# Values and forget logits ahead of queries and keys in the input projection of the last attention layer

### Which function is being tuned?

```python
def fox_attention(u, w_in, b_f, q_norm_g, k_norm_g, w_out):
    bn, sn, _ = u.shape
    proj = u @ w_in
    q, k, v, g, fl = jnp.split(proj, [D_MODEL, 2 * D_MODEL, 3 * D_MODEL, 4 * D_MODEL], axis=-1)
    q = rms_norm(q.reshape(bn, sn, FOX_HEADS, FOX_HD), q_norm_g).transpose(0, 2, 1, 3) * (FOX_HD ** -0.5)
    k = rms_norm(k.reshape(bn, sn, FOX_HEADS, FOX_HD), k_norm_g).transpose(0, 2, 1, 3)
    v = v.reshape(bn, sn, FOX_HEADS, FOX_HD).transpose(0, 2, 1, 3)
    log_f = jax.nn.log_sigmoid((fl + b_f).astype(jnp.float32))
    f_cum = jnp.cumsum(log_f, axis=1).transpose(0, 2, 1)
    ...
```

### What was edited?

The chunks of the stage are loaded in another order: first half of the values, forget logits, second half of the values, then queries and keys. The products, the copies and the splits follow that order on every engine. The value tiles have eight PSUM banks in place of four and are copied out one by one; the first ones wait only for their own row tile of the input. The forget logits use bank 0 in place of 6. Helpers `part_rows` and `values_out` hold the loops that stood in place before.

```diff
--- before.py
+++ after.py
@@ -2763,6 +2763,9 @@
 
 FT = 2 * DK
 FH = 16
+FOX_ORDER = (9, 10, 8, 11, 12, 0, 1, 2, 3, 4, 5, 6, 7)
+FOX_QK = 5
+FOX_LAST = len(FOX_ORDER) - 1
 
 
 def fox_in_tensor(k, pe):
@@ -2774,57 +2777,78 @@
             pe.wait_ge(*k.after("fox root", m - 2))
         pe.matmul(k.PS[:, 4 + m % 2, :], const(k, "pairs"), k.FX[:, m % 2, :], start=True, stop=True).then_inc(
             *k.T.step("fox sums", m))
+
+    def value_part(half, q, t):
+        pair = k.WH[k.W_AT[c + 3 * half + q]], k.WL[k.W_AT[c + 3 * half + q]]
+        mm = part_rows(k, pe, half, t, q, 4 * half + t, k.XH, k.XL, pair)
+        if q:
+            mm.then_inc(*k.T.step("fox v done", half, t))
+        elif half and t == XT - 1:
+            mm.then_inc(*k.T.step("used", c + 3))
+
+    for q in range(2):
+        chunk_pair(k, pe, c + q)
+        for t in range(XT - 1):
+            pe.wait_ge(*k.after("u lo", 2, t, 0))
+            value_part(0, q, t)
+    pe.wait_ge(*k.after("u lo", 2, XT - 1, 0))
+    pe.wait_ge(*k.after("u lo", 2, XT - 1, DK // 2))
+    for q in range(2):
+        value_part(0, q, XT - 1)
+    k.T.mark("used", c)
+    k.T.mark("used", c + 1)
+
+    wh, wl = chunk_pair(k, pe, c + 2)
+    pe.wait_ge(*k.after("fox v", 0, 0))
+    for f in range(DK):
+        w = slice(f * 16, f * 16 + 16)
+        mm = products(pe, k.PS[0:16, 0, :], wh[:, w], wl[:, w], k.XH[:, f, 0:SEQ], k.XL[:, f, 0:SEQ], f == 0, f == DK - 1)
+    mm.then_inc(*k.T.step("used", c + 2))
+    k.T.mark("fox f")
+
+    for q in range(2):
+        chunk_pair(k, pe, c + 3 + q)
+        for t in range(XT):
+            value_part(1, q, t)
+    k.T.mark("used", c + 4)
+
     for m in range(FT):
-        wh, wl = chunk_pair(k, pe, c + m // 2)
+        wh, wl = chunk_pair(k, pe, c + FOX_QK + m // 2)
         if m >= 4:
             pe.wait_ge(*k.after("fox qk", m - 4))
+        elif m:
+            pe.wait_ge(*k.after("fox v", 0, m))
+        else:
+            pe.wait_ge(*k.after("forget logits"))
         for f in range(DK):
-            if m == 0:
-                unit_columns(k, pe, 2, f)
             w = slice(((m % 2) * DK + f) * P, ((m % 2) * DK + f + 1) * P)
             mm = products(pe, k.PS[:, m % 4, :], wh[:, w], wl[:, w], k.XH[:, f, 0:SEQ], k.XL[:, f, 0:SEQ], f == 0, f == DK - 1)
         mm.then_inc(*k.T.step("fox", m))
         if m % 2:
-            k.T.mark("used", c + m // 2)
+            k.T.mark("used", c + FOX_QK + m // 2)
         if m:
+            if m <= 2:
+                pe.wait_ge(*k.after("fox v", 1, m - 1))
             sums(m - 1)
     sums(FT - 1)
-    wh, wl = chunk_pair(k, pe, c + 8)
-    for f in range(DK):
-        w = slice(f * 16, f * 16 + 16)
-        mm = products(pe, k.PS[0:16, 6, :], wh[:, w], wl[:, w], k.XH[:, f, 0:SEQ], k.XL[:, f, 0:SEQ], f == 0, f == DK - 1)
-    mm.then_inc(*k.T.step("used", c + 8))
-    k.T.mark("fox f")
-    for half in range(2):
-        for q in range(2):
-            wh, wl = chunk_pair(k, pe, c + 9 + 2 * half + q)
-            for t in range(XT):
-                if q == 0:
-                    pe.wait_ge(*(k.after("fox v", 0, t) if half else k.after("fox qk", FT - 4 + t)))
-                for f in range(4):
-                    w = slice(f * HALF, f * HALF + HALF)
-                    mm = products(pe, k.PS[:, t, :], k.XH[:, 4 * q + f, t * P:(t + 1) * P],
-                                  k.XL[:, 4 * q + f, t * P:(t + 1) * P], wh[:, w], wl[:, w], q == 0 and f == 0, q == 1 and f == 3)
-            mm.then_inc(*k.T.step("used", c + 9 + 2 * half + q))
-        k.T.mark("fox v done", half)
 
 
 def fox_in_scalar(k, act):
     c = k.FIRST[("fox_in",)]
-    split_high(k, act, c + LOOK)
-    for m in range(FT):
-        act.wait_ge(*k.after("fox", m))
-        if m % 2:
-            split_high(k, act, c + m // 2 + LOOK)
-        if m >= 2:
-            act.wait_ge(*k.after("fox qk", m - 2))
-        act.activation(k.FX[:, m % 2, :], k.PS[:, m % 4, :], ACT.Square).then_inc(*k.A.step("fox squares", m))
-        act.wait_ge(*k.after("fox sums", m))
-        act.activation(k.FX[:, m % 2, :], k.PS[:, 4 + m % 2, :], ACT.Sqrt, scale=1.0 / FOX_HD, bias=const(k, "eps")).then_inc(
-            *k.A.step("fox root", m))
-    split_high(k, act, c + 9)
+
+    def values_out(half, t):
+        act.wait_ge(*k.after("fox v done", half, t))
+        act.activation(k.FV[:, t, half * HALF:(half + 1) * HALF], k.PS[:, 4 * half + t, :], ACT.Copy).then_inc(*k.A.step("fox v", half, t))
+
+    split_high(k, act, c + 2)
+    values_out(0, 0)
+    values_out(0, 1)
+    values_out(0, 2)
+    split_high(k, act, c + 3)
+    values_out(0, 3)
+    split_high(k, act, c + 4)
     log_sigmoid_scalar(k, act, k.FL[:, 1, :], "fox")
-    split_high(k, act, c + 10)
+    split_high(k, act, c + 5)
     act.wait_ge(*k.after("forget"))
     high(k, act, k.FLR[:, :], k.FLZ[:, :], "forget blank")
     act.wait_ge(*k.A.now())
@@ -2837,12 +2861,19 @@
     high(k, act, k.FLR[64:80, :], k.FL[:, 1, :], "forget part", 2)
     act.wait_ge(*k.after("picks"))
     high(k, act, k.SEL[:, :], k.FX[:, 1, 0:FH], "fox pick")
-    for half in range(2):
-        if half:
-            split_high(k, act, c + 12)
-        act.wait_ge(*k.after("fox v done", half))
-        for t in range(XT):
-            act.activation(k.FV[:, t, half * HALF:(half + 1) * HALF], k.PS[:, t, :], ACT.Copy).then_inc(*k.A.step("fox v", half, t))
+    split_high(k, act, c + 6)
+    for t in range(XT):
+        values_out(1, t)
+    for m in range(FT):
+        act.wait_ge(*k.after("fox", m))
+        if m % 2:
+            split_high(k, act, min(c + FOX_QK + m // 2 + LOOK, c + FOX_LAST))
+        if m >= 2:
+            act.wait_ge(*k.after("fox qk", m - 2))
+        act.activation(k.FX[:, m % 2, :], k.PS[:, m % 4, :], ACT.Square).then_inc(*k.A.step("fox squares", m))
+        act.wait_ge(*k.after("fox sums", m))
+        act.activation(k.FX[:, m % 2, :], k.PS[:, 4 + m % 2, :], ACT.Sqrt, scale=1.0 / FOX_HD, bias=const(k, "eps")).then_inc(
+            *k.A.step("fox root", m))
 
 
 def fox_in_vector(k, dve):
@@ -2852,25 +2883,16 @@
         dve.wait_ge(*V.now())
         f(*a, **b).then_inc(*V.step())
     c = k.FIRST[("fox_in",)]
-    split_low(k, dve, c + LOOK)
+    split_low(k, dve, c + 2)
     finish_rows(k, dve, 1)
     do(dve.tensor_scalar, k.GQ8[:, :], param(k, "foxq"), FOX_HD ** -0.5, None, ALU.mult)
-    dve.wait_ge(*V.now())
-    for m in range(FT):
-        if m % 2:
-            split_low(k, dve, c + m // 2 + LOOK)
-        dve.wait_ge(*k.after("fox root", m))
-        do(dve.reciprocal, k.FX[:, m % 2, :], k.FX[:, m % 2, :])
-        dst = k.FQ[:, m, :] if m < DK else k.FK[:, m - DK, :]
-        do(dve.scalar_tensor_tensor, out=dst, in0=k.PS[:, m % 4, :], scalar=k.GQ8[:, :] if m < DK else param(k, "foxk"),
-           in1=k.FX[:, m % 2, :], op0=ALU.mult, op1=ALU.mult)
-        V.mark("fox qk", m)
-    split_low(k, dve, c + 9)
+    split_low(k, dve, c + 4)
     dve.wait_ge(*k.after("fox f"))
     x, e, z, q = k.FL[:, 0, :], k.FL[:, 1, :], k.FX[0:16, 0, :], k.FX[0:16, 1, :]
-    do(dve.tensor_scalar, x, k.PS[0:16, 6, :], param(k, "bf", rows=16), None, ALU.add)
+    do(dve.tensor_scalar, x, k.PS[0:16, 0, :], param(k, "bf", rows=16), None, ALU.add)
+    V.mark("forget logits")
     log_sigmoid_vector(k, dve, x, e, z, q, "fox")
-    split_low(k, dve, c + 10)
+    split_low(k, dve, c + 5)
     do(dve.memset, z, 1.0)
     do(dve.tensor_tensor_scan, e, z, x, 0.0, ALU.mult, ALU.add)
     do(dve.tensor_scalar, x, e, -1.0, None, ALU.mult)
@@ -2885,7 +2907,17 @@
     dve.wait_ge(*k.after("forget part", 1))
     do(dve.tensor_tensor, e, e, k.FXR[0:16, 0, :].bitcast(F32), ALU.subtract)
     V.mark("forget rest", 1)
-    split_low(k, dve, c + 12)
+    split_low(k, dve, c + 6)
+    dve.wait_ge(*V.now())
+    for m in range(FT):
+        if m % 2:
+            split_low(k, dve, min(c + FOX_QK + m // 2 + LOOK, c + FOX_LAST))
+        dve.wait_ge(*k.after("fox root", m))
+        do(dve.reciprocal, k.FX[:, m % 2, :], k.FX[:, m % 2, :])
+        dst = k.FQ[:, m, :] if m < DK else k.FK[:, m - DK, :]
+        do(dve.scalar_tensor_tensor, out=dst, in0=k.PS[:, m % 4, :], scalar=k.GQ8[:, :] if m < DK else param(k, "foxk"),
+           in1=k.FX[:, m % 2, :], op0=ALU.mult, op1=ALU.mult)
+        V.mark("fox qk", m)
 
 
 
@@ -3282,6 +3314,8 @@
             new = [new[i] for i in EVEN_ORDER]
         if st[0] == "latent":
             new = [new[i] for i in LATENT_ORDER]
+        if st[0] == "fox_in":
+            new = [new[i] for i in FOX_ORDER]
         if st[0] in ("even_out", "fox_out", "mlp"):
             new[-3], new[-2] = new[-2], new[-3]
         out += new
```

### What does the profiler show before the change?

One profiled execution on the slowest core, in us unless ns is written; L12 is line 12 of the kernel. 1 busy time (PEld: TensorE's weight loads), 2 busy tenths in 40 slices (PEclk: granted clock), 3 DMA queues, 4 the chain that ended last, 5 costly groups with the idle time before them and its releaser, 6 DMA issues.

```text
span 2516.9 us, 27896 instructions
## 1 busy us (share of the span) xinstructions
PE 2273.0 (90%) x10800; PEld 1578.8 (63%) x10800; DVE 1244.3 (49%) x1835; ACT 782.9 (31%) x1367; POOL 126.3 (5%) x154
## 2 busy tenths in 40 slices
PE   5899996988989999699779999999978888999997
PEld 5533334876843333467557888877657766788886
DVE  5411115556641111587466456568737845633455
ACT  4211113455201111463134223234326633422321
POOL 1111110000011111000000000000000000000000
PEclk9999997999879999899689999999989989999999
DMA  7889977210879996812013344322100031322320
GB/s 274 321 340 385 400 289 281 81 51 1 317 281 376 384 385 244 319 65 98 17 50 129 131 151 151 116 84 85 67 17 1 1 134 67 117 79 98 117 76 34
DMA packets 90851, 416.22 MB, mean 165 GB/s; under 512 B 16600, under 2 KB 16960, under 8 KB 51408
## 3 DMA queue, kind: packets, MB, share of 16 engines
q1 hardware_dynamic: 71024, 373.26, 38.7%
q0 software_dynamic: 19696, 41.17, 4.5%
HBM read 516.34 MB, written 31.98 MB: 218 GB/s over the span
## 4 chain that ended last, share of the span: by engine, by line
PE 75%; DVE 16%; ACT 4%; DMA 2%; issue 2%; POOL 0%; DVEq 0%; ACTq 0%; POOLq 0%
PE psum L109 15%; PE psum L111 15%; PE psum L110 15%; PE psum L875 14%; PE psum L898 7%; DVE w_low L316 2%; PE psum L865 2%; ACT w_high L292 1%; DVE w_low L1039 1%; DVE rg_in L2373 1%; PE psum L588 1%; DVE gla_head L2373 1%; DMA rows<-in_rows 1%; PE psum L885 1%; PE psum L2775 1%
## 5 line engine op out<-in xcount | busy, mean ns | idle before, releaser
L316 DVE TENSOR_TENSOR w_low<-raw,w_high 128x2048 fp32r<-128x2048 f32 (+2 forms) x110 | 245.5, 2238 | 246.8 <-ACT w_high L292 232.3
L109 PE MATMUL psum<-x_high,w_high 128*128 128x512 f32 x848 | 347.9, 410 | 18.4 <-DVE x_low L1039 10.2
L110 PE MATMUL psum<-x_high,w_low 128*128 128x512 f32 x848 | 339.1, 400 | 0.0
L111 PE MATMUL psum<-x_low,w_high 128*128 128x512 f32 x848 | 337.5, 398 | 0.0
L292 ACT ACTIVATE w_high<-raw 128x2048 fp32r<-128x2048 f32 (+2 forms) x110 | 204.7, 1870 | 293.5 <-PE psum L111 277.8
L109 PEld LDWEIGHTS psum<-x_high,w_high 128*128 128x128 f32 x848 | 160.3, 189 | 66.0 <-ACT u_tile L1827 7.7
L111 PE MATMUL psum<-w_low,mlp_high 128*128 128x512 f32 x512 | 201.7, 394 | 0.0
L110 PE MATMUL psum<-w_high,mlp_low 128*128 128x512 f32 x512 | 200.7, 392 | 0.0
L109 PE MATMUL psum<-w_high,mlp_high 128*128 128x512 f32 x512 | 199.1, 389 | 1.3 <-DVE mlp_low L1039 1.3
L110 PEld LDWEIGHTS psum<-x_high,w_low 128*128 128x128 f32 x848 | 160.3, 189 | 43.8 <-issue 6.4
L111 PEld LDWEIGHTS psum<-x_low,w_high 128*128 128x128 f32 x848 | 160.3, 189 | 39.1 <-issue 0.8
(11 more groups left out here) (553 smaller groups left out, 4022.8 us busy)
## 6 DMA issues: line engine op xcount, KB each, us to landing
raw_in_x<-in_moe SPq DMA_DIRECT2D x72, 1024.0 KB
raw<-in_moe SPq DMA_DIRECT2D x72, 1024.0 KB
raw<-in_mlp SPq DMA_DIRECT2D x64, 1024.0 KB
raw_in_high<-in_moe SPq DMA_DIRECT2D x54, 1024.0 KB
raw_in_low<-in_moe SPq DMA_DIRECT2D x54, 1024.0 KB
raw<-in_ada SPq DMA_DIRECT2D x48, 1024.0 KB
raw_extra<-in_moe SPq DMA_DIRECT2D x36, 1024.0 KB
raw<-in_evin SPq DMA_DIRECT2D x10, 1024.0 KB
```

The source lines that it names most:

```text
L109: pe.matmul(out, ah, bh, start=first, stop=False)
L110: pe.matmul(out, al, bh, start=False, stop=False)
L111: return pe.matmul(out, ah, bl, start=False, stop=last)
L316: dve.tensor_tensor(wl[:, 0:w], k.RAW[k.RAW_AT[c]][:, 0:w], wh[:, 0:w].bitcast(F32), ALU.subtract).then_inc(*k.V.step("low", c))
```

### What were the times without the change?

| what | value |
|---|---|
| time, median of 3 runs (lowest to highest) | 2530.25 us (2517.27 to 2535.28) |
| span of the profiled execution | 2516.9 us |
| TensorE busy, of the span | 2273.0 us, 90% |
| VectorE busy | 1244.3 us, 49% |
| ScalarE busy | 782.9 us, 31% |
| mean granted TensorE clock | 0.943 |
| chain that ended last | TensorE 75%, VectorE 16%, ScalarE 4%, DMA 2%, issue 2% |

### What was predicted before the run?

TensorE was taken to bound the stage, with only gaps and slow clock to win: 24 us won, 7 lost at the longer end, net 17 to 18 us, giving 2512 us, 8 in 10 between 2498 and 2526 us.

### Did it help?

Run time went down by 0.84%.

| what | before | after |
|---|---|---|
| time, median of 13 runs each (lowest to highest) | 2527.97 us (2514.03 to 2535.28) | 2505.19 us (2492.8 to 2513.31) |
| ratio after to before | | 0.9916, 95% interval 0.9895 to 0.9937 |
| profiled execution: time, span | span 2516.9 us | 2513.31 us, span 2511.3 us |
| the stage, from the last transposes of its input to the first attention score | 189.0 us | 170.1 us |
| kernel behind the first score | 626.0 us | 622.3 us |

What follows compares the result with a forecast made beforehand.

Steps and rivals of the forecast that it cites:

- Won in the stage: Input stage, TensorE: closing the gaps was to win 3.1 + 5.8 + 7.0 + 7.9 = 24 us.
- four gaps: Stretches of TensorE in the stage, 6.5, 12.25, 9.3 and 10.2 us long, losing 4.6, 5.8, 7.0 and 7.9 us.
- last stretch: Fourth stretch of TensorE in the stage: 10.2 us long, its matmuls need 2.3 us, 7.9 us lost and to be won.
- price for the start: First stretch: products wait 3.1 us for the input's last quarter; that comes back, the slow clock stays.
- Lost at the end: Last product to first attention score: about 16 us (root 0.7, reciprocal-and-scale pairs 8.2, blanks and low parts 7.0) against 9.0; 7 lost.
- the scores may start at the slow clock: After the longer end of the stage, TensorE may start the attention scores at the slow clock; no separate size given.
- Slow restarts: In the four stretches, part of the 4.6 to 7.9 us losses was a granted TensorE clock of 0.51 to 0.72.
- the last gap: Fourth stretch of the stage: a weight split that waits for its buffer; 7.9 us to be won.
- The step that was only half right: the order: Forget chain run under 22 us of second-half values, 5.6 us forget product covering the next split; all three later gaps close.
- The strongest way to slower: Late second-half value splits: two stalls with slow restarts, 7 to 8 us each, plus longer end and cold attention; about 2534 us.

### Why was the prediction right, and where it was not?

**The main cause.** The kernel got faster because TensorE no longer idles in the input stage of the last attention layer while a weight split waits in the queue of VectorE or ScalarE behind work that nothing urgent needs. The two waits for splits, 11.9 us in all in the trace of before, are at zero after, and the slow clock behind each went with them. A third wait, of 3.1 us for a tile's squares that stood behind a split on ScalarE, shrank to 1.3 us. One of the waits in the trace of before, first VectorE with the end of the log-sigmoid chain and the split behind it, then the product of TensorE that waited:

```profile
1834.70 0.68 DVE L2547 SCALAR_TENSOR_TENSOR fox_forget<-fox_forget 16x512 f32<-16x512 f32 x1
1835.31 2.27 DVE L316 TENSOR_TENSOR w_low<-raw,w_high 128x2048 fp32r<-128x2048 f32 x1
```

```profile
1837.72 0.77 PE L109 MATMUL psum<-w_high,x_high 128*128 128x512 f32 x1 [5.50 <-DVE w_low L316]
```

The stage, from the end of the last transposes of its input to the first attention score, shrank from 189.0 to 170.1 us. That the splits' places do it, and not the order of values before queries, is shown by the kernel before with its splits and one group of copies moved earlier and nothing else: its stage took 169.9 us and the kernel ran at 0.9911 of the time of before (0.9883 to 0.9938), against 0.9916 for the change. How much of that the one group of copies gives wasn't measured apart.

The order's own share is small. Up to its last product that kernel took 160.8 us and the changed kernel 153.9, of which 0.9 is a sum that moved behind that point. So the new order wins 6 us there, by the early start (4.0 us of waiting) and two smaller waits, and gives 7 us back in its longer end.

**Won in the stage.** Forecast were 24 us, out of four gaps with their slow restarts. 24 products take 5.56 us at full clock and the sum behind a tile 0.86, so the work up to the end of the last tile is 4 x 11.1 + 5.6 + 16 x 5.56 + 15 x 0.86 = 152 us. The changed kernel needs 153.9 us for it, and its 2 us too many are the start, whose products begin 0.43 us apart. Before, the last product ended 180.0 us behind the start, with one sum more done, so 27 us were lost: 25 us won, right to about 1 us. Of these, 18.1 us are TensorE's idle time (3.1, 3.1 and 11.9 us of waits), the other 7 are slow clock. The forecast's last stretch holds 9 matmuls, which need 2.1 us and not 2.3; that moves its 24 us by 0.2. Its price for the start, 3.1 us, has no run of its own: with the wait for the whole input put into the changed kernel, the wait was 5.1 us and the stage 6.2 us longer.

**Lost at the end.** Forecast were about 16 us for the new end against 9.0 before, from the durations of a root, two reciprocals with their scalings, the blanks and the low parts. It measured 16.2 us. Right. In the stage this makes 18.9 us against the 17 to 18 forecast, 0.9 of it because one sum that stood ahead of the end before is now part of it. That the scores may start at the slow clock cost nothing against before: their first 5 us ran at 0.66, and at 0.50 before.

**Slow restarts.** They were priced inside each stretch, and the traces bear that out. In the trace of before, nine products behind the 5.5 us wait take 3.9 us where 2.1 would do at full clock, 1.8 us lost; with that split alone moved ahead of the chain, wait and slow products both went. With a wait of 5.51 us put into the changed kernel the restart lost the same 1.8 us, at a granted clock of 0.50. The slow stretches that no gap interrupts show 0.50, the 147 busy us behind the start 1.00. The Trainium skill, in TensorE: Matmul & The Clock Gate, section What's actually happening, names two states, 1.2 GHz when idle and 2.4 GHz when busy; the traces agree. The clock at the start of the stage isn't set by the change: in the traces of two kernels that are the same up to there, the first 6.5 us ran at 0.68 in one and at 0.93 in the other, 6 matmuls or 1.3 us apart.

**The step that failed: why the last gap was there.** The prediction called it "a split that waits for its buffer". It didn't wait for its buffer. The split of the third value chunk goes into the buffer of the forget chunk, which TensorE had left at about 1820.9 us, and ScalarE began it at 1852.75 us, because in its queue it stood behind the copies of the first half of values. The trace of before, ScalarE's timeline:

```profile
1850.82 2.07 ACT L2845 ACTIVATE fox_v<-psum 128x512 f32<-128x512 f32 x4 [5.26 <-PE psum L111]
1852.75 3.73 ACT L292 ACTIVATE w_high<-raw 128x2048 fp32r<-128x2048 f32 x2
```

With that split put right behind the forget product and the copies ahead of the forget parts, in the old order and with the same buffers, the wait went: 0.8 us are left there, and they are for a copy. The Trainium skill, in Perfetto Trace Analysis, section Optimization Strategy, says that gaps which repeat on the engine that should be full can mean too few buffers. Here two gaps of 5.5 and 6.4 us looked like that, and both closed, to 0.8 us in all, with three split buffers as before. The Trainium skill, in Perfetto Trace Analysis, section Tensor Engine Instruction, calls VectorE and ScalarE strict first-in, first-out; the traces agree: in the changed kernel with one split put back behind the chain, that split started the instant the chain ended, at 1749.77 us.

**The step that was only half right: the order.** The prediction counted on the forget chain running under 22 us of second-half values. It does run there, but that cover closes nothing by itself: with one split put back behind the chain, in the new order, 5.5 us of waiting came back and the stage took 176.1 us against 170.1.

**The strongest way to slower** was that the splits of the second half come late, since their buffers come free only when the whole first half is done. They came in time: VectorE made both between 1745.21 and 1749.8 us, the first in 2.3 us, and its products start at 1748.5 us, right behind the forget product, with about 1 us to spare. The forecast's price for such a stall, 7 to 8 us, fits: with one of these splits put back behind the chain, wait and restart took 5.5 + 1.8 = 7.3 us.

**The size.** Forecast 2512 us and 18 us of gain, measured 2505.19 us and 21 us (interval 16 to 27), with the kernel of before at 2527.97 us where the forecast had started from 2530.25. Besides the 18.9 us of the stage the profiled pair shows 3.7 us behind the first score; they are told of below. The range of 2498 to 2526 us held the time.

### What carries over to other kernels?

When TensorE waits for a weight split, ask first where the split stands in the queue of the engine that makes it, and what it stands behind. A split should stand right behind the last reader of its buffer and ahead of every long chain that nothing waits for soon. Moving it is a change of a few lines and here gave as much as a new order of the whole stage. A new order that closes gaps also moves the end of the stage: write down what then stands between the last product and the first of the next stage, since here 7 of 25 us were given back there. What both together would give, the early splits with the early start and the short end, wasn't tried.

### What was not expected?

Behind the first score nothing differs in the program, and yet the kernels fall into two groups. From the first score to the end of the span the three kernels of the old order took 626.0, 625.8 and 625.1 us, the three of the new order 622.3, 623.1 and 623.3. The same 2642 matmuls run there, and TensorE's waits behind the first score add up to 37.3 to 37.9 us in all six. What differs is how long the matmuls take: TensorE is busy for 571.5 to 572.3 us in the old order and for 568.8 to 569.7 in the new. One place where the granted clock differs is right after the attention. The same 5 us, 133 to 138 us behind the first score, before and after (span, busy by engine, granted clock, DMA share, GB/s):

```profile
2023.90:2028.90 5.00, 4.32 (x15) 3.73 (x14) 0.00 (x0) 0.59 (x1) 0.00 (x0) 0.50 0.17 28
```

```profile
2022.02:2027.02 5.00, 4.32 (x20) 3.77 (x19) 0.00 (x0) 0.59 (x1) 0.00 (x0) 0.86 0.37 115
```

Equal busy time, but 20 matmuls instead of 15: in the three kernels of the old order the clock there was 0.50, in those of the new order 0.76 to 0.86. TensorE had idled 3.7 us and then 1.4 us just before in both. Why the full clock comes back sooner after the new order isn't settled; with one profile of each kernel it may also be chance.
